# First mixer: the inverse roots of k and q as per-token columns instead of broadcast rows

**Profile.** The page is one execution under the profiler, slowest core; times in us unless marked ns, Lnnn a source line. Parts: engine busy times, 40 slices in busy tenths (PEclk is TensorE's granted clock), DMA queues, the critical chain, the costliest instruction groups (busy, mean ns, idle before and its releaser), DMA issues.

```text
span 1958.2 us, 31630 instructions
## 1 busy us (share of the span) xinstructions
PE 1852.4 (95%) x12704; PEld 1631.2 (83%) x12704; DVE 1477.6 (75%) x2325; ACT 1066.0 (54%) x1741; POOL 214.5 (11%) x190
## 2 busy tenths in 40 slices
PE   6899999989999998999799989998999899989998
PEld 5898888789978887888699978877888799978887
DVE  5666799867568987888687777998777777776565
ACT  5545555663555456556634565446666744556554
POOL 0300111111011111111000001110111100001111
PEclk9999999999999999999899989999999999999999
DMA  5233898432369864555343439884555343344452
GB/s 226 94 128 108 327 351 330 151 130 101 117 230 351 322 235 161 228 220 219 130 144 116 174 143 370 353 319 149 212 185 180 144 151 120 118 172 164 180 194 87
DMA packets 53283, 383.52 MB, mean 196 GB/s; under 512 B 5905, under 2 KB 6033, under 8 KB 6929
## 3 DMA queue, kind: packets, MB, share of 16 engines
q1 hardware_dynamic: 53136, 381.50, 51.8%
HBM read 380.43 MB, written 1.05 MB: 195 GB/s over the span
## 4 chain that ended last, share of the span: by engine, by line
PE 76%; DVE 12%; ACT 6%; issue 4%; DMA 2%; POOL 0%; SPq 0%; DVEq 0%; ACTq 0%
PE quad L499 20%; PE quad L500 10%; PE quad L489 6%; PE quad L490 6%; PE quad L491 6%; PE works L511 5%; PE works L513 4%; PE works L512 4%; ACT w_hi L962 2%; DVE w_lo L1273 2%; DVE mx L1392 2%; DMA raw<-w 2%; PE works L670 1%; DVE mx L1433 1%; PE works L880 1%
## 5 line engine op out<-in xcount | busy, mean ns | idle before, releaser
L1273 DVE TENSOR_TENSOR w_lo<-raw,w_hi 128x1024 fp32r<-128x1024 f32 x572 | 700.8, 1233 | 220.0 <-ACT w_hi L962 218.4
L499 PE MATMUL quad<-h_two,w_hi 128*128 128x512 f32 x2112 | 753.4, 400 | 15.2 <-DVE h_two L1281 9.8
L962 ACT ACTIVATE w_hi<-raw 128x1024 fp32r<-128x1024 f32 x572 | 596.1, 1054 | 210.6 <-PE quad L500 93.2
L500 PE MATMUL quad<-h_two,w_lo 128*128 128x256 f32 x2112 | 595.3, 282 | 0.0
L499 PEld LDWEIGHTS quad<-h_two,w_hi 128*128 128x128 f32 x2112 | 399.8, 189 | 116.7 <-issue 19.5
L500 PEld LDWEIGHTS quad<-h_two,w_lo 128*128 128x128 f32 x2112 | 402.0, 190 | 1.9
L1780 POOL TENSOR_TENSOR g_lo<-hid,g_hi 128x256 fp32r<-128x256 f32 x140 | 177.4, 1268 | 1513.3 <-ACT g_hi L992 1513.3
L489 PE MATMUL quad<-h_two,w_hi 128*128 128x256 f32 x960 | 279.5, 291 | 5.7 <-DVE w_lo L1273 5.7
L490 PE MATMUL quad<-h_two,w_hi 128*128 128x256 f32 x960 | 273.1, 284 | 0.0
L491 PE MATMUL quad<-h_two,w_lo 128*128 128x256 f32 x960 | 273.0, 284 | 0.0
L489 PEld LDWEIGHTS quad<-h_two,w_hi 128*128 128x128 f32 x960 | 185.8, 194 | 9.7 <-issue 7.9
(11 more groups left out here) (405 smaller groups left out, 2215.8 us busy)
## 6 DMA issues: line engine op xcount, KB each, us to landing
raw<-w SPq DMA_DIRECT2D x294, 1024.0 KB, 4.9
mx<-w SPq DMA_DIRECT2D x64, 1024.0 KB, 7.0
par<-p_in SPq DMA_DIRECT2D x2, 1110.0 KB, 7.8
x<-x_in SPq DMA_DIRECT2D x1, 1024.0 KB, 6.1
mx<-bt_in SPq DMA_DIRECT2D x2, 512.0 KB, 5.9
out<-x SPq DMA_DIRECT2D x4, 256.0 KB, 2.4
con<-const_in SPq DMA_DIRECT2D x1, 428.0 KB, 3.1
par<-p_in SPq DMA_DIRECT2D x1, 225.0 KB, 6.2
```

Of the source, the lines that this page charges most:

```text
L499: mm(o, hi, h_two[:, kt, :, :], start=kt == 0, stop=False, skip_group_check=True)
L500: return mm(o[:, 0:T], lo, h_hi[:, kt, :], start=False, stop=kt == DT - 1, skip_group_check=True)
L962: f(w_hi[:, v % SLOTS, :], raw[:, chunk_of_unit[v] % RAWS, (v % 2) * UNIT:(v % 2 + 1) * UNIT], ACT.Copy).then_inc(s_hi_ready, 1)
L1273: v.tensor_tensor(w_lo[:, q % SLOTS, :], raw[:, chunk_of_unit[q] % RAWS, (q % 2) * UNIT:(q % 2 + 1) * UNIT], w_hi[:, q % SLOTS, :].bitcast ...
```

**Starting point.**

- median of 3 runs: 1961.69 us (1956.49 to 1962.04)
- profiled execution: 1960.0 us, span 1958.2 us
- TensorE busy (matmul): 1852.4 us, 95%
- VectorE busy: 1477.6 us, 75%
- ScalarE busy: 1066.0 us, 54%
- GpSimd busy: 214.5 us, 11%
- chain that ended last: TensorE 76%, VectorE 12%, ScalarE 6%, issue 4%, DMA 2%
- mean granted TensorE clock: 0.979

**Reference program.**

```python
qkv = jax.nn.silu(causal_depthwise_conv(qkv, dn_conv_w))
q = l2_normalize(q per head)        # x * rsqrt(sum(x*x) + EPS)
k = l2_normalize(k per head)
beta = sigmoid(b_in);  g = -exp(a_log) * softplus(a_in + dt_bias)
q = q * DK ** -0.5;  g = cumsum(g) in the chunk
decay = exp(g_i - g_j), causal
k_beta, v_beta = k * beta, v * beta
a_mat = strict(k_beta @ k.T * decay) + eye
u, w = solve(a_mat, [v_beta, k_beta * exp(g)])
qk = q @ k.T * decay;  q_dec = q * exp(g);  k_dec = k * exp(g_last - g)
# per chunk, with the state S:
v_new = u - w @ S
o = q_dec @ S + qk @ v_new
S = S * exp(g_last) + k_dec.T @ v_new
# then
o = o * rsqrt(mean(o*o) + EPS) * dn_norm_g * silu(z)
```

**Change tried.** The broadcast rows of inverse roots for q and k, and the products that normalize q and k, are gone. For k, one factor is the reciprocal of its sum of squares, taken by VectorE, which is multiplied into beta ("nroot 1"); its square root goes into the factor hb of v ("tokk" on ScalarE, "tokv" on VectorE). For q, the sum of squares is kept, with its constant, and added to the argument of the root of the output's normalization ("nroot 0", "nroot 3"). GpSimd's products of the decay with beta wait for the new beta. In the list of steps, "nsum 0" moves behind "lvt 2", "kk" and "kq" stand together behind "pair 9", and units are placed otherwise. Left out below: semaphore declarations, the table NROWS, and unchanged lines.

```diff
@@ -66,11 +66,11 @@
     [("norm", 0), ("pair", 0), ("crow", 0), ("lead", 1), ("silu", 0), ("pair", 1), ("gates", 0), ("lead", 6),
-     ("silu", 1), ("pair", 6), ("gsum", 0), ("lead", 2), ("pair", 2), ("nsum", 0), ("decay", 0), ("lead", 3), ("silu", 2),
-     ("pair", 3), ("lead", 8), ("silu", 3), ("pair", 8), ("lead", 9), ("nsum", 1), ("pair", 9), ("nroot", 1),
-     ("nrow", 1), ("lead", 4), ("kk", 0), ("nrow", 0), ("pair", 4), ("kq", 0), ("lead", 5),
-     ("silu", 4), ("lvt", 1), ("tokk", 0), ("pair", 5), ("lvx", 1), ("lead", 10), ("silu", 5), ("lvt", 2),
-     ("pair", 10), ("lvx", 2), ("lead", 11), ("lvt", 3), ("pair", 11), ("lvx", 3), ("lead", 12), ("lvt", 4),
+     ("silu", 1), ("pair", 6), ("gsum", 0), ("lead", 2), ("pair", 2), ("lead", 3), ("decay", 0), ("silu", 2),
+     ("pair", 3), ("lead", 8), ("silu", 3), ("pair", 8), ("lead", 9), ("nsum", 1), ("nroot", 1), ("pair", 9), ("kk", 0),
+     ("kq", 0), ("lead", 4), ("pair", 4), ("lead", 5), ("silu", 4), ("lvt", 1), ("tokk", 0), ("pair", 5), ("lvx", 1),
+     ("lead", 10), ("silu", 5), ("lvt", 2), ("nsum", 0), ("nroot", 0), ("lvx", 2),
+     ("pair", 10), ("lvt", 3), ("lead", 11), ("lvx", 3), ("pair", 11), ("lead", 12), ("lvt", 4),
      ("pair", 12), ("lvx", 4), ("lead", 13), ("lvt", 5), ("pair", 13), ("lvx", 5), ("tokv", 0), ("lead", 7),
@@ -326,6 +324,14 @@
+        def chunk_heads(a):
+
+            return a.rearrange("p (c h) -> p c h", c=TT)
+
+        def head_chunks(a):
+
+            return a.rearrange("p (h c) -> p c h", c=TT)
+
@@ -695,6 +701,8 @@
                 elif kind == "nsum":
+                    if i == 0:
+                        pe.wait_ge(s_kd_done, 8 * (L + 1))
                     if i == 2:
@@ -707,9 +715,7 @@
                 elif kind == "nrow":
-                    pe.wait_ge(s_rs_done, 3 * L + max(i, 1))
-                    if i == 0:
-                        pe.wait_ge(s_qk_ready, 4 * L + 2)
+                    pe.wait_ge(s_rs_done, 2 * L + i - 1)
                     for j, dst in enumerate((work[2], work[3]) if i == 3 else (stat, turned)):
@@ -718,7 +724,7 @@
                 elif kind == "kk":
-                    pe.wait_ge(s_qk_ready, 4 * L + 2)
+                    pe.wait_ge(s_silu_done, 6 * L + 4)
                     pe.wait_ge(s_gc_sb, L + 1)
@@ -726,7 +732,7 @@
                 elif kind == "kq":
-                    pe.wait_ge(s_qk_ready, 4 * (L + 1))
+                    pe.wait_ge(s_silu_done, 6 * L + 4)
                     pe.wait_ge(s_egr_done, L + 1)
@@ -736,8 +742,10 @@
                     if kind == "tokk":
-                        pe.wait_ge(s_qk_ready, 4 * (L + 1))
+                        pe.wait_ge(s_silu_done, 6 * L + 4)
+                        pe.wait_ge(s_beta_done, L + 1)
                     else:
+                        pe.wait_ge(s_qb_done, L + 1)
                         pe.wait_ge(s_silu_done, 6 * (L + 1))
@@ -1115,17 +1123,18 @@
                     squares(n["sq"], lambda j: work[j][:] if i == 3 else src[:, 2 * j:2 * j + 2, :], n_ready, count=2)
-                elif kind == "nroot":
-                    act.wait_ge(s_pe_stat, n["sq"])
+                elif kind == "nroot" and i >= 2:
                     rt = sm["rt"]
-                    if i == 1:
-                        f(rt[:, 0:8], turned[:, 0:8], ACT.Sqrt, scale=float(HD), bias=4 * EPS * HD)
-                        f(rt[:, 8:16], turned[:, 8:16], ACT.Sqrt, bias=4 * EPS).then_inc(s_rt_done, 1)
-                    elif i == 2:
+                    if i == 2:
+                        act.wait_ge(s_pe_stat, n["sq"])
                         f(rt[:, 16:24], turned[:, 0:8], ACT.Sqrt, scale=1.0 / HD, bias=EPS).then_inc(s_rt_done, 1)
                     else:
-                        f(rt[:, 24:32], work[2][:, 0:8], ACT.Sqrt, scale=4.0 / HD, bias=4.0 * EPS).then_inc(s_rt_done, 1)
+                        act.wait_ge(s_t3_done, L + 1)
+                        f(rt[:, 24:32], rt[:, 0:8], ACT.Sqrt).then_inc(s_rt_done, 1)
                 elif kind == "tokk":
+                    act.wait_ge(s_beta_done, L + 1)
+                    f(sm["rt"][:, 8:16], sm["rs"][:, 0:8], ACT.Sqrt).then_inc(s_rt_done, 1)
+                    act.wait_ge(s_bke_done, L + 1)
                     for c, src in enumerate((stat, turned)):
@@ -1418,8 +1427,6 @@
                     v.tensor_scalar(sm["ngc"], sm["gc"][:, 0:8], -1.0, None, ALU.mult).then_inc(s_dd_done, 1)
-                    dve.wait_ge(s_act_eg, L + 1)
-                    link(v.tensor_tensor(sm["bke"], sm["beta"], sm["eg"], ALU.mult))
                 elif kind == "pair" and B == 1 and i < 6:
@@ -1468,13 +1475,31 @@
                                                p1_(L, "dn_g"), zs[:, 2 * j:2 * j + 2, :], ALU.mult, ALU.mult)
+                elif kind == "nroot" and i == 0:
+                    dve.wait_ge(s_pe_stat, n["sq"])
+                    v.tensor_scalar(sm["rs"][:, 8:16], turned[:, 0:8], 4 * EPS * HD, 16 * EPS * EPS * HD, ALU.mult, ALU.add)\
+                        .then_inc(s_qb_done, 1)
+                elif kind == "nroot" and i == 1:
+                    dve.wait_ge(s_pe_stat, n["sq"])
+                    rk = sm["rs"][:, 0:8]
+                    link(v.tensor_scalar(rk, turned[:, 8:16], 4 * EPS, None, ALU.add))
+                    link(v.reciprocal(rk, rk))
+                    v.tensor_tensor(chunk_heads(sm["beta"]), chunk_heads(sm["beta"]), head_chunks(rk), ALU.mult)\
+                        .then_inc(s_beta_done, 1)
+                    dve.wait_ge(s_beta_done, L + 1)
+                    dve.wait_ge(s_act_eg, L + 1)
+                    v.tensor_tensor(sm["bke"], sm["beta"], sm["eg"], ALU.mult).then_inc(s_bke_done, 1)
                 elif kind == "nroot":
+                    if i == 3:
+                        dve.wait_ge(s_pe_stat, n["sq"])
+                        dve.wait_ge(s_qb_done, L + 1)
+                        v.scalar_tensor_tensor(sm["rt"][:, 0:8], work[2][:, 0:8], 4.0 / HD, sm["rs"][:, 8:16], ALU.mult,
+                                               ALU.add).then_inc(s_t3_done, 1)
                     dve.wait_ge(s_rt_done, 3 * L + i)
-                    a, b = {1: (0, 16), 2: (16, 24), 3: (24, 32)}[i]
-                    v.reciprocal(sm["rs"][:, a:b], sm["rt"][:, a:b]).then_inc(s_rs_done, 1)
+                    v.reciprocal(sm["rs"][:, 8 * i:8 * i + 8], sm["rt"][:, 8 * i:8 * i + 8]).then_inc(s_rs_done, 1)
                 elif kind == "nrow":
                     for j, rows in enumerate((work[2], work[3]) if i == 3 else (stat, turned)):
-                        dve.wait_ge(s_pe_nrow, 8 * L + 2 * NROWS[i] + j + 1)
+                        dve.wait_ge(s_pe_nrow, 4 * L + 2 * (i - 2) + j + 1)
                         if i == 2:
@@ -1482,12 +1507,9 @@
                         else:
-                            dst = (qT, kT, None, hf)[i][:, 2 * j:2 * j + 2, :]
-                            ins = v.tensor_tensor(dst, dst, rows[:].rearrange("p (n t) -> p n t", t=T), ALU.mult)
-                            if i == 3:
-                                ins.then_inc(s_hf_done, 2)
-                            else:
-                                ins.then_inc(s_qk_ready, 1)
+                            dst = hf[:, 2 * j:2 * j + 2, :]
+                            v.tensor_tensor(dst, dst, rows[:].rearrange("p (n t) -> p n t", t=T), ALU.mult)\
+                                .then_inc(s_hf_done, 2)
                 elif kind == "kk":
@@ -1512,6 +1534,8 @@
                 elif kind == "tokv":
+                    dve.wait_ge(s_rt_done, 3 * L + 1)
+                    link(v.tensor_tensor(chunk_heads(sm["hb"]), chunk_heads(sm["hb"]), head_chunks(sm["rt"][:, 8:16]), ALU.mult))
                     dve.wait_ge(s_pe_tokv, 2 * (L + 1))
@@ -1784,7 +1808,7 @@
                 if kind == "decay":
-                    pool.wait_ge(s_gates_done, L + 1)
+                    pool.wait_ge(s_beta_done, L + 1)
                     for c in range(TT):
@@ -1796,7 +1820,7 @@
                 elif kind == "kq":
-                    pool.wait_ge(s_qk_ready, 4 * (L + 1))
+                    pool.wait_ge(s_silu_done, 6 * L + 4)
                     pool.wait_ge(s_egr_done, L + 1)
```

More of the change, by code:

```diff
@@ L156, in units_of @@
     return 2 if (kind, i) == ("out", DT - 2) else UNITS_OF.get(kind, 0)
-NROWS = {1: 0, 0: 1, 2: 2, 3: 3}
 def numbered():
@@ L371, in build @@
          s_pe_grow, s_egr_done, s_dec_done, s_decm_done, s_pool_db,
-         s_conv_done, s_th_done, s_silu_done, s_rt_done, s_rs_done, s_pe_nrow, s_qk_ready, s_pe_kk, s_lt_done,
+         s_conv_done, s_th_done, s_silu_done, s_rt_done, s_rs_done, s_pe_nrow, s_beta_done, s_bke_done, s_qb_done, s_t3_done, s_pe_kk, s_lt_done,
          s_pe_kq, s_qk_done, s_l0_masked, s_x0_done, s_ltc_done, s_xi_ready, s_zeroed, s_spread, s_pe_tokk, s_pe_tokv, s_kd_done, s_vb_done, s_pool_lts,
@@ L383, in build @@
             pe_gc gc_sb dd_done act_eg pe_grow egr_done dec_done decm_done pool_db
```

(2 more changed lines are left out.)

**Effect.** About level: a run takes 0.32% less time than it did.

The changed kernel takes 1955.76 us (median of 20 runs, 1948.71 to 1963.80), the kernel before 1961.96 us beside it (20 runs, 1955.29 to 1968.46). The ratio is 0.9968, with a 95% interval of 0.9955 to 0.9982: faster by 0.32%, about 6.2 us, where 13 us were forecast.

What follows compares the result with a forecast made beforehand. The prediction took the order of TensorE's queue, busy nearly throughout, as the bound. Per layer about 10 us removed less 4 given back made some 6 to 7 us, 13 us over two: 1949 us, range 1940 to 1959.

Steps and rivals of the forecast that it cites:

- The removed broadcasts: Per layer, both broadcasts of inverse roots of q and k leave TensorE, taking off 3.0 and 1.95 us.
- the balance of waits: TensorE, per layer: waits of 2.7 and 2.4 us go; new ones of some 1.5 and 1.5 to 2 us come.
- the 2.7 us ahead of the first broadcast: TensorE's wait per layer for the square roots and the reciprocal, claimed to go: 2.7 us.
- the 2.4 us ahead of q's sums: TensorE's wait for ScalarE's squares before the column sums of q, claimed to go: 2.4 us per layer.
- 1.5 us for q's squares: Behind "lvt 2", q's sums wait for squares ScalarE makes only after its "lvt 2" copy: some 1.5 us given back.
- 1.5 to 2 us ahead of "lead 5": VectorE's "kk" and "kq" behind GpSimd end just beyond about 10 us of cover; "lead 5" waits 1.5 to 2 us.
- 6 to 7: Net gain per layer: 10 us less 4 given back, some 6 to 7 us, 13 us over two layers.
- a longer root chain: At the layer's end, the longer chain of roots may add 0.3 us.
- ScalarE's decay work: An earlier TensorE meets ScalarE's work on the decay again: 0.5 us given back.

**Why the forecast had the direction right and the size at twice the truth.**

The forecast was 1949 us, 13 us less than before; measured were 1955.76 against 1961.96 us, 6.2 us less (ratio 0.9968, 0.9955 to 0.9982).

**The main cause.** Only the work that left TensorE became a gain, and the waits and the low clock that were to leave with it did not go. In the two mixers TensorE had 3.6 and 4.3 us less work at the full clock. Its idle time there went from 10.9 and 11.2 us to 12.8 and 11.2 us, and the time lost to the low clock from 5.1 and 6.5 us to 4.9 and 6.8 us. TensorE runs ahead and then waits for VectorE and ScalarE: it reaches "lvt 1" 10.3 and 10.8 us earlier than before, counted from the start of each mixer, and is only 0.9 and 4.1 us early at "lvt 4". Of what it gave back there, 1.95 us per layer are the sums of q, which only moved. The rest is waits and the half clock behind them.

Even the shorter work is a gain in the new order only. With the new arithmetic in the old order of the steps the kernel took 1963.7 us, 1.0012 of the time before: TensorE had 4.6 and 4.0 us less work in the two mixers, and idle time and low clock grew by as much. What the new order would bring with the old arithmetic was not tried. With useless matmuls of 3.7 us per layer put ahead of the wait for "lvt 2" in the changed kernel, the kernel took 1956.25 us, the same as without them. In the first layer they lay in a wait of 3.1 us and delayed "lvt 2" by 0.4 us; in the second they delayed it by 1.8 us, and less time went to the low clock (5.0 instead of 6.8 us).

**The removed broadcasts.** The forecast took off 3.0 and 1.95 us per layer for them. The first ran partly at the low clock (granted 0.75 in that stretch); at the full clock each is 1.95 us. TensorE's work, at the full clock, fell by 3.6 and 4.3 us in the two layers. So this term was right in kind and about 1 us too large: the low clock was counted as if it left with the matmuls, and as much of it was there afterwards, in other places.

**The waits.** The step that failed is the balance of waits: the forecast took off 5.1 us per layer, the 2.7 us ahead of the first broadcast and the 2.4 us ahead of q's sums, and gave 3 to 3.5 us back. Those two waits did go, and a third of 0.5 us with them. But 7.5 and 5.5 us of others came in the two layers. The waits for split weights rose from 2.7 to 6.6 us (3.0 to 6.5 in the second layer), the wait ahead of "lvt 2" from 0.8 to 3.1 us (0.8 to 1.7), and q's sums wait 1.1 us.

**What was named as given back.** The forecast had 1.5 us for q's squares (measured 1.1) and 1.5 to 2 us ahead of "lead 5" (measured 2.25, with "kk" and "kq" at 1.95 us each as it had them, though these are 16 products in 32 records and not 32 products), behind GpSimd's work, which had moved into VectorE's way; the chain that ended last shows the same order. What it did not have are the waits for split weights ahead of that, 3.0 us in three pieces where 1.4 to 1.7 us had been in one, the longer wait ahead of "lvt 2" (2.3 and 0.9 us more), and the low clock.

**The sum.** The forecast's own terms add up to 5.8 to 6.3 us per layer, some 12 us; "6 to 7" and 13 us are rounded up. Against 6.0 us the two layers, with 2.0 and 4.1 us, miss 4.0 and 1.9 us. Idle time is 2.9 and 1.1 us of that (the 0.8 us that the forecast gave to a longer root chain and to ScalarE's decay work counted as waits), the low clock 0.9 and 1.4 us, and the work itself 0.3 and -0.4 us. That the layers differ by 2 us is largely how much they waited ahead of "lvt 2", which one trace does not explain.

**The suspects by themselves.** GpSimd's late product with beta looked like the culprit, as it stands on the chain that ended last. With that product made early, from a stand-in for beta that lacks k's factor, TensorE's wait ahead of "lead 5" fell from 2.25 to 0.19 us, but the mixers grew from 141.4 and 141.2 to 142.1 and 143.8 us. GpSimd's work then lay beside a convolution, whose six operations on VectorE took 4.63 us instead of 2.71, and TensorE waited 2.7 us for weights there; the mixers also lost 1.6 and 1.4 us more to the low clock. The Trainium skill, "SBUF — State Buffer", section "Who interferes with whom", has VectorE and GpSimd share one pair of ports under an exclusive lock. The traces agree that VectorE is slower beside GpSimd (four copies of diagonal blocks took 2.70 us instead of 1.24), and cannot show the lock itself. Moving q's sums out of the solve changed nothing (1956.17 us). Leaving the square root for v out of ScalarE's queue, and its table load of 1.28 us with it, did: 1951.7 us, mixers shorter by 1.8 and 2.4 us, with the wait ahead of "lvt 2" down from 3.1 to 1.7 us and from 1.7 to 0.8 us. The Trainium skill, "ScalarE: Activation LUTs", section "What ACT_TABLE_LOAD costs", gives 1283 ns for the load and another 1380 ns of drain. The trace agrees on the first, and shows no drain, since the copy before ended at 91.11 us and the root began at 92.42 us. So the root, which the change moved to a place where ScalarE feeds the solve, is one measured part of the shortfall, about 4 us of the 7 by the medians (ratio 0.9948, 0.9930 to 0.9966, against 0.9968, 0.9955 to 0.9982: the intervals overlap). The rest is not tied to one instruction by a run. What the trace offers is the place of the update that "lvt 2" waits for: it stands behind a weight split and a convolution in VectorE's order, although its operands were there at 93.86 us and VectorE was idle until 95.67 us; it began at 99.59 us. Putting it ahead of them was not tried.

**What to carry to other kernels.**

A wait that you remove from the busiest engine is a gain only as far as the engines that feed it have the slack to follow: add up their chain to the next place where all meet (here the update ahead of "lvt 2"), and take the later of the two arrivals. Check it cheaply by putting useless work, no longer than the wait, just ahead of the next wait; if the next step starts when it did, further work taken from the engine there is worth little. Look at the granted clock beside it, as on TensorE such work can also keep the clock up. Look too at whether the operation that is waited for stands behind others in its engine's order that it does not need. And price removed matmuls at the full clock: here the low clock mostly followed waits (not near 145 us), and as much of it was there after the change as before.

**What was unexpected of the hardware.**

- TensorE's clock was low after a stop as short as 2.4 us (the wait of q's sums in the kernel before, which began near 49.5 us). Its windows there, with the granted clock third from the end:

```profile
48.00:52.00 4.00, 1.62 (x15) 1.42 (x13) 3.22 (x8) 3.99 (x9) 0.00 (x0) 1.00 0.37 152
52.00:56.00 4.00, 4.00 (x30) 4.00 (x31) 2.77 (x10) 2.17 (x5) 0.00 (x0) 0.84 0.70 260
56.00:60.00 4.00, 4.00 (x28) 4.00 (x27) 0.00 (x0) 3.94 (x12) 2.15 (x4) 0.73 0.01 2
```

- A stop of 2.25 us in the changed kernel was followed by a granted clock of 1.00 in the first layer (86 to 90 us) and of 0.57 in the second (446 to 450 us), with the same work behind it. One trace of one layer does not tell what a stop costs.
- Useless matmuls of 3.7 us in the place of a stop of 3.1 us kept the clock at 1.00 up to 104 us; time lost to the low clock fell from 4.9 and 6.8 us per mixer to 3.4 and 5.0 us, which about paid for what they delayed (0.4 and 1.8 us at "lvt 2" in the two layers).
